# A mixture-of-experts kernel whose three weight places get fixed ranges of experts, with unused blocks spread between them

### What does this kernel compute?

```python
D_MODEL, N_EXPERTS, N_GROUPS, TOP_K, EXPERT_FF = 1024, 16, 4, 2, 512

def swiglu(x, wg, wu, wd):
    return (jax.nn.silu(x @ wg) * (x @ wu)) @ wd

def moe(v, router_w, router_bias, w_gate, w_up, w_down, s_gate, s_up, s_down):
    B, T, D = v.shape
    xt = v.reshape(B * T, D)
    aff = jax.nn.sigmoid((xt @ router_w).astype(F32))
    sel = (aff + router_bias).reshape(-1, N_GROUPS, EXPERTS_PER_GROUP)
    g_idx = jnp.argmax(jnp.sum(lax.top_k(sel, TOP_K)[0], axis=-1), axis=-1)
    in_group = jnp.take_along_axis(sel, g_idx[:, None, None], axis=1)[:, 0]
    _, local = lax.top_k(in_group, TOP_K)
    e_idx = g_idx[:, None] * EXPERTS_PER_GROUP + local
    w = jnp.take_along_axis(aff, e_idx, axis=-1)
    w = w / jnp.sum(w, axis=-1, keepdims=True)
    gates = jnp.einsum('nk,nke->ne', w, jax.nn.one_hot(e_idx, N_EXPERTS, dtype=F32)).astype(xt.dtype)
    out = swiglu(xt, s_gate, s_up, s_down)
    for e in range(N_EXPERTS):
        out = out + gates[:, e:e + 1] * swiglu(xt, w_gate[e], w_up[e], w_down[e])
    return out.reshape(B, T, D)
```

### What does the change do?

Experts 0 to 5, 6 to 10 and 11 to 15 get one weight place each. The unused blocks of a place are distributed evenly between its experts, and are computed with the weights of the expert in front of them. If one of the three ranges has more blocks than its place, the factor `fits` is 0 and the blocks lie as before. The block table now comes from `start`, each expert's first block.

```diff
@@ -40,6 +40,7 @@
 NE, FF = 16, 512
 LWC = float(np.exp(-0.5))
 NSLOT = 3
+LANES = (0, 6, 11)
 SLOT = 4096
 BLOCK = 32
 n_slots = 2 * T + NE * BLOCK
@@ -92,6 +93,9 @@
     lower = (np.arange(4)[:, None] > np.arange(4)[None, :]).astype(np.float32)
     c["routing"] = np.tile(np.concatenate([lower.reshape(-1), np.arange(NE), np.arange(48), BLOCK * np.arange(1, 17)]), (P, 1)).astype(np.float32)
     c["routing"] = np.concatenate([c["routing"], (i % 32)[:, None] == np.arange(NE)[None, :]], 1).astype(np.float32)
+    ends = LANES[1:] + (NE,)
+    within = np.concatenate([-np.arange(b - a) / (b - a) for a, b in zip(LANES, ends)])
+    c["routing"] = np.concatenate([c["routing"], np.tile(within, (P, 1))], 1).astype(np.float32)
     c["quarter_sum"] = ((i % 32)[:, None] == np.arange(2)[None, :]).astype(np.float32)
     c["stackid"] = (s == t).astype(np.float32)
     one = np.ones((P, 2, 8, L), np.float32)
@@ -1567,7 +1571,7 @@
         m_sil, m_hid = region(3072, 256), region(3584, 256)
         m_squares = region(0, TT, D), region(14520, 2, D)
         m_ysh = region(4096, TT, D)
-        m_before, m_rc = region(8192, P), region(8320, 112)
+        m_before, m_rc, m_lanes = region(8192, P), region(8320, 128), region(8448, 24)
         m_rw, m_bias, m_logit_parts = region(16800, KD, 32), region(8544, NE), region(17056, T)
         m_t = region(8560, 1608)
         m_table = region(10168, 96).bitcast(mybir.dt.uint32)
@@ -1613,11 +1617,12 @@
             flat16 = [m_t[:, i * 64:i * 64 + 16 * nt].rearrange("p (t x) -> p t x", t=nt) for i in range(8)]
             gt = m_t[:, 512:512 + 64 * nt].rearrange("p (a i j) -> p a i j", i=4, j=4)
             eq = m_t[:, 768:768 + 64 * nt].rearrange("p (a i j) -> p a i j", i=4, j=4)
-            by_block = m_t[:, 512:512 + 768].rearrange("p (b e) -> p b e", b=48)
+            by_block = m_t[:, 512:512 + 48 * (NE - 1)].rearrange("p (b e) -> p b e", b=48)
             over = m_t[:, 512:512 + NE * (n // BLOCK - 1)].rearrange("p (e j) -> p e j", e=NE)
             tiny = m_t[:, 1280:1280 + 160].rearrange("p (i t g) -> p i t g", i=10, t=4)[:, :, 0:nt, :]
             expert_row = m_t[:, 1440:1440 + 64].rearrange("p (i e) -> p i e", i=4)
             block_row = m_t[:, 1504:1600].rearrange("p (i b) -> p i b", i=2)
+            lane_row = m_lanes
             sums, roots = m_t[:, 1600:1600 + nt], m_t[:, 1604:1604 + nt]
             aff, sel, rank, mask, weight, gates, slot1, late = range(8)
             lower, number, block_no = m_rc[:, 0:16].rearrange("p (i j) -> p i j", i=4), m_rc[:, 16:32], m_rc[:, 32:80]
@@ -1932,13 +1937,41 @@
                 dve.step(v.reciprocal(tiny[:, 3, :, 0:1], tiny[:, 2, :, 0:1]))
                 dve.step(vmul(flat16[gates], flat16[weight], tiny[:, 3, :, 0:1].to_broadcast([P, nt, NE])))
 
+            def spread_experts(start, upto):
+
+                v, one = nc.vector, nc.vector.scalar_tensor_tensor
+                second, third, last = start[:, LANES[1]:LANES[1] + 1], start[:, LANES[2]:LANES[2] + 1], upto[:, NE - 1:NE]
+                fits, used, late_used = lane_row[:, 0:1], lane_row[:, 1:2], lane_row[:, 2:3]
+                over0, over1, shift2 = lane_row[:, 3:4], lane_row[:, 4:5], lane_row[:, 5:6]
+                over2, dummies = lane_row[:, 6:7], lane_row[:, 8:24]
+                reached = m_t[:, 512:512 + NE * (NE - 1)].rearrange("p (e j) -> p e j", e=NE)
+                within = m_rc[:, 112:128]
+                dve.step(vsub(used, third, second))
+                dve.step(vsub(late_used, last, third))
+                dve.step(v.tensor_scalar(fits, second, float(in_place[0]), None, ALU.is_le))
+                dve.step(one(fits, used, float(in_place[1]), fits, ALU.is_le, ALU.mult))
+                dve.step(one(fits, late_used, float(in_place[2] - 1), fits, ALU.is_le, ALU.mult))
+                dve.step(one(over0, second, float(in_place[0]), fits, ALU.subtract, ALU.mult))
+                dve.step(one(shift2, third, float(in_place[0] + in_place[1]), fits, ALU.subtract, ALU.mult))
+                dve.step(one(over1, used, float(in_place[1]), fits, ALU.subtract, ALU.mult))
+                dve.step(one(over2, late_used, float(in_place[2] - 1), fits, ALU.subtract, ALU.mult))
+                for p, over in enumerate((over0, over1, over2)):
+                    c = slice(LANES[p], (LANES + (NE,))[p + 1])
+                    dve.step(v.tensor_scalar(dummies[:, c], within[:, c], over, 0.01, ALU.mult, ALU.add))
+                dve.step(v.tensor_tensor(reached, dummies.unsqueeze(2).to_broadcast([P, NE, NE - 1]),
+                                         number[:, 1:NE].unsqueeze(1).to_broadcast([P, NE, NE - 1]), ALU.is_ge))
+                dve.step(v.tensor_reduce(dummies, reached, AX.X, ALU.add))
+                dve.step(vadd(start, start, dummies))
+                dve.step(v.tensor_scalar(start[:, LANES[1]:LANES[2]], start[:, LANES[1]:LANES[2]], over0, None, ALU.subtract))
+                dve.step(v.tensor_scalar(start[:, LANES[2]:NE], start[:, LANES[2]:NE], shift2, None, ALU.subtract))
+
             def route_slots():
 
                 v = nc.vector
                 pos = ps[7][:, 0:NE * nt].rearrange("p (t x) -> p t x", t=nt)
                 count = ps[7][:, 64:64 + NE]
                 dve.wait_ge(*at("positions"))
-                more, upto, start, end = (expert_row[:, i, :] for i in range(4))
+                more, upto, start, first_row = (expert_row[:, i, :] for i in range(4))
                 J = n // BLOCK - 1
                 dve.step(v.tensor_tensor(over, count.unsqueeze(2).to_broadcast([P, NE, J]),
                                          limits.unsqueeze(1).to_broadcast([P, NE, J]), ALU.is_gt))
@@ -1946,8 +1979,9 @@
                 dve.step(v.tensor_tensor_scan(upto, ones[:, 0:NE], more, 0.0, ALU.mult, ALU.add))
                 dve.step(vadd(upto, upto, number))
                 dve.step(vsub(start, upto, more))
-                dve.step(v.tensor_scalar(start, start, float(BLOCK), 1.0, ALU.mult, ALU.add))
-                dve.step(v.tensor_tensor(flat16[late], pos, start.unsqueeze(1).to_broadcast([P, nt, NE]), ALU.add), "positions used")
+                spread_experts(start, upto)
+                dve.step(v.tensor_scalar(first_row, start, float(BLOCK), 1.0, ALU.mult, ALU.add))
+                dve.step(v.tensor_tensor(flat16[late], pos, first_row.unsqueeze(1).to_broadcast([P, nt, NE]), ALU.add), "positions used")
                 dve.step(vmul(flat16[slot1], flat16[late], flat16[mask]))
                 a, s, b = slot_rows[:, :, 0:1], tiny[:, 9, :, 0:1], slot_rows[:, :, 1:2]
                 dve.step(v.tensor_reduce(a, flat16[slot1], AX.X, ALU.max))
@@ -1955,11 +1989,9 @@
                 dve.step(vsub(b, s, a))
                 dve.step(v.tensor_scalar(slots[:, 0:nt, :], slot_rows, -1.0, None, ALU.add), "slots")
 
-                used, expert, new = block_row[:, 0, :], block_row[:, 0, :], block_row[:, 1, :]
-                dve.step(v.tensor_scalar(end, upto, 1.0, None, ALU.add))
-                dve.step(v.tensor_scalar(used, block_no, upto[:, NE - 1:NE], None, ALU.min))
-                dve.step(v.tensor_tensor(by_block, used.unsqueeze(2).to_broadcast([P, 48, NE]),
-                                         end.unsqueeze(1).to_broadcast([P, 48, NE]), ALU.is_ge))
+                expert, new = block_row[:, 0, :], block_row[:, 1, :]
+                dve.step(v.tensor_tensor(by_block, block_no.unsqueeze(2).to_broadcast([P, 48, NE - 1]),
+                                         start[:, 1:NE].unsqueeze(1).to_broadcast([P, 48, NE - 1]), ALU.is_ge))
                 dve.step(v.tensor_reduce(expert, by_block, AX.X, ALU.add))
                 dve.step(v.tensor_tensor(new[:, 1:48], expert[:, 1:48], expert[:, 0:47], ALU.not_equal))
                 dve.step(v.memset(new[:, 0:1], 1.0))
```

### What does the profiler show before the change?

The page is one execution under the profiler, slowest core; times in us unless marked ns, Lnnn a source line. Parts: engine busy times, 40 slices in busy tenths (PEclk is TensorE's granted clock), DMA queues, the critical chain, the costliest instruction groups (busy, mean ns, idle before and its releaser), DMA issues. The chain is left out here.

```text
span 2369.5 us, 58411 instructions
## 1 busy us (share of the span) xinstructions
PE 1976.5 (83%) x26021; PEld 1357.2 (57%) x26021; DVE 951.9 (40%) x1675; ACT 701.9 (30%) x1524; POOL 331.0 (14%) x211
## 2 busy tenths in 40 slices
PE   6999998998989788889396897678888887967775
PEld 3777765446744344445243783678888855634333
DVE  3184244783051111111434774666676552211112
ACT  3234543763230000000314223545544222000001
POOL 1443400003310000000110541311122000000000
PEclk8999998998989899989698997899999978988888
DMA  8544525004374897977520300000000025999984
GB/s 301 196 178 167 189 107 200 14 1 142 108 274 165 312 340 269 343 250 273 164 97 27 107 27 1 3 4 4 4 4 4 4 92 173 323 381 348 343 316 177
DMA packets 184017, 381.14 MB, mean 161 GB/s; under 512 B 14394, under 2 KB 43670, under 8 KB 183510
## 3 DMA queue, kind: packets, MB, share of 16 engines
q1 hardware_dynamic: 165216, 343.82, 40.7%
q10 hardware_dynamic: 15094, 20.99, 2.9%
q0 software_dynamic: 3456, 12.58, 1.4%
HBM read 634.54 MB, written 25.95 MB: 279 GB/s over the span
## 5 line engine op out<-in xcount | busy, mean ns | idle before, releaser
L1810 PE MATMUL banks<-arena 128*32 128x256 f32 x1696 | 234.1, 424 | 94.6 <-DMA arena<-in_exp_w_up_dram 94.6
L369 PE MATMUL banks<-parts 128*128 128x512 f32 (+1 forms) x1096 | 243.9, 375 | 22.1 <-DVE parts L383 11.3
L1811 PE MATMUL banks<-arena 128*32 128x256 f32 x1696 | 234.1, 424 | 0.0
L369 PEld LDWEIGHTS banks<-parts 128*128 128x128 f32 x1096 | 195.2, 193 | 59.4 <-DVE parts L383 11.5
L1810 PEld LDWEIGHTS banks<-arena 128*32 128x32 f32 x1696 | 105.5, 120 | 184.4 <-DMA arena<-in_exp_w_up_dram 102.9
L377 DVE TENSOR_TENSOR arena<-banks,arena 64x256 f32<-64x256 f32 (+3 forms) x128 | 65.5, 512 | 339.3 <-ACT arena L1876 244.5
L2559 PE MATMUL banks<-arena 64*64 64x64 f32 x4224 | 159.5, 225 | 49.5 <-DVE arena L380 19.2
L1876 ACT ACTIVATE arena<-banks 64x256 f32<-64x256 f32 x78 | 29.7, 381 | 573.3 <-PE banks L1811 573.3
L2559 PEld LDWEIGHTS banks<-arena 64*64 64x64 f32 x4224 | 148.2, 140 | 53.0 <-DVE arena L380 20.5
L2559 PE MATMUL banks<-ring 64*64 64x64 f32 x4224 | 159.2, 225 | 8.0 <-issue 7.8
L369 PE MATMUL banks<-arena,ring 128*128 128x256 f32 (+1 forms) x528 | 156.5, 459 | 8.5 <-PEq L316 8.5
(11 more groups left out here) (368 smaller groups left out, 3601.9 us busy)
## 6 DMA issues: line engine op xcount, KB each, us to landing
arena<-in_exp_w_gate_dram SPq DMA_DIRECT2D x106, 1024.0 KB
arena<-in_exp_w_up_dram SPq DMA_DIRECT2D x106, 1024.0 KB
arena<-in_exp_w_down_dram SPq DMA_DIRECT2D x53, 2048.0 KB
ring<-in_exp_w_gate_dram SPq DMA_DIRECT2D x50, 1024.0 KB
ring<-in_exp_w_up_dram SPq DMA_DIRECT2D x50, 1024.0 KB
ring<-in_exp_w_down_dram SPq DMA_DIRECT2D x25, 2048.0 KB
ring<-in_w_mod_dram SPq DMA_DIRECT2D x24, 2048.0 KB, 9.1
ring<-in_ab_w_in_dram SPq DMA_DIRECT2D x10, 2048.0 KB, 13.9
```

The source lines that it names most:

```text
L369: m = nc.tensor.matmul(o, a, b, start=first and n == 0, stop=last and n == len(pairs) - 1)
L1810: nc.tensor.matmul(o[r:r + BLOCK, 0:256], x, up[:, k, c], start=k == 0, stop=k == KD - 1)
L1811: m = nc.tensor.matmul(o[64 + r:64 + r + BLOCK, 0:256], x, gate[:, k, c], start=k == 0, stop=k == KD - 1)
```

### How long did it take before?

| what | value |
|---|---|
| time, median of 3 runs | 2374.63 us (2372.46 to 2385.29) |
| span of the profiled execution | 2369.5 us |
| TensorE busy | 1976.5 us (83%) |
| VectorE busy | 951.9 us (40%) |
| expert blocks of layer 0, first to last SiLU (47) | 775.8 to 1121.8 us |
| expert blocks of layer 1, first gate/up matmul to last down matmul (31) | 2059.8 to 2342.9 us |
| bytes moved by SyncE's DMA queue | 343.82 MB |

### Faster or slower?

The edit cost 1.0% of the run time.

The kernel became slower: 2398.81 us (median of 4 runs, 2396.0 to 2406.74) against 2376.14 us for the kernel before in the same comparison (4 runs). The ratio is 1.0104, 95% interval 1.0078 to 1.0131. The profiled execution has a span of 2394.2 us, against 2369.5 us.

A forecast was written before the change was run, and what follows sets the result against it. The prediction took both expert stages to be bound by weight loads: 2374.6 - 18 (layer 1's load) - 17 (layer 0's loads and spacing) + 2 (routing) = about 2342 us, 8 times in 10 between 2316 and 2373.

The forecast's parts named there:

- 18 us off in layer 1's expert stage: Layer 1's expert stage: one 6.29 MB load less, 17.8 us off, since the DMA engines are full there.
- 17 off in layer 0's: Layer 0's expert stage: one to two loads less and better spacing against about 52 us of waits, some 17 us off.
- Both stages wait for weights, not for arithmetic: Both expert stages: weights hold them up; DMA engines 0.99 busy at 353 GB/s in layer 1, 0.85 at 301 in layer 0.
- One load less in layer 1, one to two in layer 0: Expert loads: starting places at an expert's first block gives exactly 16 a layer, from up to 18.
- The unused blocks come between experts, which gives loads more room: Expert stages: unused blocks, before all at the end of place 2, move between experts; better spacing within layer 0's 17 us.
- The term for the routing: Each layer's routing, ahead of the block table: about 17 small VectorE operations, about 2 us a layer if fully exposed.
- The strongest way to the other side: Neither layer fits, or two places' loads share blocks: only routing steps left, 2379 us; slower by over 0.5%: chance 0.08.

The follow-up runs named there:

- the other order: The change with only its unused blocks placed elsewhere, by constants made for this input, so the same loads fall at other steps: 2361.49 us, ratio 0.995 to the kernel before.

### Why was the prediction wrong?

The forecast was 2342 us, 8 times in 10 between 2316 and 2373; the kernel took 2398.8. The sum had 18 us off in layer 1's expert stage, 17 off in layer 0's and 2 us of routing added. Measured were 19.4 us more, 10.9 us more, and nothing that shows in the total.

**The main cause of the slowdown is the order of the expert loads.** The change puts the loads of the three weight places on neighbouring steps, where they queue for the same DMA engines; in between the engines have nothing to load, since a place can only load when its own last block has been read. It was shown in this way: with the same ranges, the same routing instructions, the same loads and only the unused blocks put elsewhere, so that the loads fell at better distances, the kernel took 2361.5 us in place of 2398.8, and the expert stages 327.8 and 281.9 us in place of 356.9 and 297.0. Where three loads followed one another in layer 0, the DMA engines were full for 51 us at 364 GB/s; in a gap of 27 us without loads just before, they moved 127 GB/s. With the order of before put back and all new routing steps kept, it took 2371.4 us, no different from the kernel before (ratio 0.999, 0.9969 to 1.0011).

**"Both stages wait for weights, not for arithmetic" was right of some steps only, and the conclusion from it was wrong.** TensorE was busy 293.8 of layer 0's 346.0 us and 214.0 of layer 1's 277.6; it waited at the steps whose loads came close to others. The DMA share of 0.99 was that of 60 us in layer 1; the whole stage had 0.94 at 334 GB/s. The prediction turned the 6.29 MB load not made in layer 1 into 17.8 us, the load's time at full bandwidth, and took some 17 us in layer 0 without working them out. A load not made gives its transfer time back only if something waits for just that transfer. A load alone costs TensorE almost nothing: 35 loads of layer 0, over five kernels, that came four or more steps after the last one had step intervals of 5.6 to 9.6 us, where undisturbed steps have 5.6 to 6.4. The 27 that came one or two steps after another had 12.2 to 20.9 us. Which load is left out, and what stood beside it, decides its worth.

**"One load less in layer 1, one to two in layer 0" was wrong for layer 1.** The issues of the traces show 17 and 16 loads before, 16 and 16 after. Only layer 0 had an expert that crossed from one place into the next. In layer 1 there was nothing to save, and the forecast put 17.8 us there. The 343.82 MB of the queue could not tell the layers apart; the issue durations (at most 0.10 us skipped, 0.37 us or more for a real one) could have.

**"The unused blocks come between experts, which gives loads more room" is the step that failed most.** It looks at one place alone. Even spacing in each of three places says nothing of the distance between places. In layer 0 it made three loads at steps 37, 38 and 39: 51.7 us for four steps (37 to 40), where the kernel before took 37.5. In layer 1 it made loads at 5, 6, 7, 8 and again at 17, 18, 19 and 23, 24, 25, with none at 9 to 11, at 14 to 16 and from 26 on; before, the loads never lay more than three steps apart until step 25. In layer 1 the mean DMA share fell from 0.94 to 0.88 and TensorE's idle time rose by 13.3 us.

**The unused blocks at the end were not waste.** In layer 1 before, the third weight place loaded once and never again, so every third step was free of loads. With ranges of experts, this place has five loads of its own that stand beside those of the other two. With the ranges alone and the unused blocks at the end of each place, the kernel was slower still, 2411.8 us; even spreading gave some of it back. The ranges are not costly by themselves: with the same ranges and the loads at better distances the kernel took 2361.5 us, less than the kernel before. What its loads cost alone was not tested.

**The term for the routing was small, and did not show.** The text said about 2 us a layer if fully exposed, and the sum took 2 us for both. The path from the counts to the block table grew from 6.1 to 9.6 us in layer 1, 3.5 us, and with all new routing steps kept and the old order put back nothing of it could be measured in the total (ratio 0.999, up to 1.0011).

**The strongest way to the other side was named, and its price was wrong.** "The even spacing puts loads of two places on the same blocks" came close to what happened; the loads fell on neighbouring blocks, up to four in a row. It was given only the price of the routing steps, 2379 us, as if loads that collide could do no worse than save nothing. They added 30.3 us in the two stages. Part of it is no wait at all: TensorE had the same matmuls in layer 0 and was busy 9.9 us longer with them, at a granted clock of 0.88 in place of 0.93. More of them, behind waits, ran at the lower of its two clocks, 1.2 GHz (32 down matmuls in 3.64 us at a granted clock of 0.50, where a later block took 1.73 us at 1.00).

**What stays open.** Outside the two stages the span became 5.6 us shorter. With the old order and the new routing steps the rest was 1.1 us longer than before (1747.0 us against 1745.9), and with the other order too (1747.0); with the ranges and no spreading it was 1750.5. These are single executions, and no experiment tells whether the differences are more than their scatter.

### What carries over to other kernels?

When several buffers are loaded in turn over one set of DMA engines, write down at which step each load falls, for all buffers together, before changing how work is divided: here the distance between neighbouring loads, and how many follow closely, set the stalls, and not the number of loads. A load that came alone cost little here, so little can be won by saving it, and idle-looking work (here the unused blocks of one place) may be what hides the loads of the others. For single-buffered places, compare a load's transfer time with the steps to the next load (here 17.8 us and about 6 us a step, so three steps), and spread the loads over the joint order of steps; to spread evenly within each place can make the joint order worse.

### What was unexpected of the hardware?

- Over layer 1's stage the DMA engines moved 334 GB/s before and 313 after, with 366 and 367 GB/s in the best of the 60-us windows read. The Trainium skill, "DMA: Bandwidth & Descriptors", section "Specifications", gives a limit of about 358 GB/s from HBM for one core. The stages' means lie below it, the best windows a little above, and slices of 7.4 us of layer 1 after the change reach 409 GB/s. The rates also count the blocks' rows, some of which are written and not read (29 stores of 128 KB in the stage), but two such stores in a slice would make only 35 GB/s of it (an estimate). So short stretches went above that figure on this core; no run here gives the limit itself.
- Behind waits, part of the next matmuls ran at half speed (granted clock 0.50 after one of 4.02 us), and in this change it cost as much as the waits' own growth: over the two stages of the change TensorE's idle time grew by 1.0 + 13.3 us and the busy time of the same matmuls by 9.9 + 6.1 us.
- A skipped conditional load costs its queue 0.07 to 0.10 us to issue, and a real one 0.37 us to several us when others are in front of it (up to 10.42 us seen, with the ranges and no spreading). That makes the issue durations a direct record of which loads moved data.
